# A decoder layer on eight cores: query panels between key and value panels, gate rows later, last chunks asked for earlier, ones multiplied in four waits

### What does this kernel compute?

```python
def decoder_layer(x, p, wkv0, shift0, kv_caches, prm):
    h = rmsnorm(x, norm_mix)
    z = h @ w_in
    z_rwkv, z_q, z_k, z_v, z_gate = jnp.split(z, [...], axis=-1)
    rwkv_out, wkv_T, shift_T = rwkv_branch(z_rwkv, shift0, wkv0, ...)   # token shift, low-rank decay and rates,
                                                                       # S = S diag(w) + (S a) b^T + v k^T ; y = S r
    for gi in range(N_GROUPS):                                         # windows 128, 512, 2048; dilations 1, 4, 16
        o, l = dilated_attn(q[:, :, gi], k[:, :, gi], v[:, :, gi], DILATIONS[gi], ...)
        outs.append(o); lses.append(l); new_kv.append(...)
    alpha = jax.nn.softmax(jnp.stack(lses, axis=2), axis=2)
    attn = jnp.einsum('ntgh,ntghe->nthe', alpha, jnp.stack(outs, axis=2))
    gates = jax.nn.sigmoid(z_gate)
    mixed = gates[..., :D_MODEL] * (rwkv_out @ w_branch_rwkv) + gates[..., D_MODEL:] * (attn @ w_branch_attn)
    x = x + mixed @ w_out
    x = x + jnp.square(jax.nn.relu(rmsnorm(x, norm_mlp) @ w_ff1)) @ w_ff2
    x = x + jax.nn.sigmoid(rmsnorm(x, norm_ple) @ w_ple_gate) * (p @ w_ple)
    return x, new_kv, wkv_T, shift_T
```

### Which lines change?

The ten panels stand in another order, with the query panels between the others, so a raw slot goes by the panel's place and a slot of the cut weights by its place among the panels that are cut. The gate rows' product comes behind the products of the second panel; the products use seven PSUM banks in place of eight. VectorE takes the first three products out before it adds the last third's squares. In `rwkv` the store of the shift rows and the first two of the four chunks are issued before the last states are stored. Products of ones by ones are issued on TensorE ahead of four of its waits.

```diff
-PANELS = ("lora", "k2", "v2", "k1", "v1", "k0", "v0", "q0", "q1", "q2")
+def keep_busy(nc, out, ones, n):
+
+    for _ in range(n):
+        nc.tensor.matmul(out[:, 0:P], ones, ones, start=True, stop=True)
+
+PANELS = ("lora", "k2", "v2", "q2", "k1", "q1", "v1", "k0", "q0", "v0")
...
-    jobs.insert(7, (0, "gate", 0, 1, (O0 - 1, T)))
+    jobs.append((0, "gate", 0, 1, (O0 - 1, T)))
...
-        CUT = 7
+        cuts = [i for i, name in enumerate(PANELS) if name[0] != "q"]
+        ordinal_cut = {i: c for c, i in enumerate(cuts)}
+        at_panel = lambda name: panel_jobs[PANELS.index(name)]
+        gate_job, BANKS = panel_jobs[0][-1], 7
...
-        part = lambda t, i: wide(t, i % 2)[:, :, 0:AW if i else P]
-        bank = lambda n: psum[:, n % 8, :]
+        part = lambda t, i: wide(t, (i if t is raw else ordinal_cut[i]) % 2)[:, :, 0:AW if i else P]
+        bank = lambda n: psum[:, n % BANKS, :]
...
                 for i in range(2, len(PANELS)):
                     if used_raw[i - 2]:
                         sp.wait_ge(full, used_raw[i - 2][-1] + 1)
-                    sp.wait_ge(cut_low, min(i - 1, CUT))
+                    if i - 2 in ordinal_cut:
+                        sp.wait_ge(cut_low, ordinal_cut[i - 2] + 1)
                     sp.dma_start(raw[:, i % 2, :], ins["panels"][i]).then_inc(p_in[i % 2], 16)
...
-                    if n in (3, 6, 7):
-                        total(n // 3 - 1 + (n == 7))
-                    if n == 7:
+                    if n in (3, 6, 8):
+                        total({3: 0, 6: 1, 8: 2}[n])
+                    if n == gate_job:
                         pe.wait_ge(tables_in, 32)
                         pe.wait_ge(root, 6)
...
-                    if n >= 8:
-                        evacuated(pe, n - 8)
-                    if n == 15:
-                        pe.wait_ge(token_kept, 1)
-                    if i < CUT and kind not in ("gate", "vs"):
-                        pe.wait_ge(cut_low, i + 1)
+                    if n >= BANKS:
+                        evacuated(pe, n - BANKS)
+                    if kind in ("q", "vs"):
+                        pe.wait_ge(p_in[i % 2], 16 * (i // 2) + 16)
                     elif kind != "gate":
-                        pe.wait_ge(p_in[i % 2], 16 * (i // 2) + 16)
-                    s = i % 2
+                        pe.wait_ge(cut_low, ordinal_cut[i] + 1)
+                    s, c = i % 2, ordinal_cut.get(i, 0) % 2
...
                     if i >= 2:
-                        act.wait_ge(full, used_cut[i - 2][-1] + 1)
+                        act.wait_ge(full, used_cut[cuts[ordinal_cut[i] - 2]][-1] + 1)
...
-                    if n == 7:
+                    if n == 8:
                         roots(2)
...
-                    if n == panel_jobs[0][-1]:
+                    if n == gate_job:
...
-                    if i + 2 < CUT and n == used_cut[i][-1]:
-                        cut(i + 2)
-                    if n == panel_jobs[3][-1]:
+                    if i in ordinal_cut and ordinal_cut[i] + 2 < len(cuts) and n == used_cut[i][-1]:
+                        cut(cuts[ordinal_cut[i] + 2])
+                    if n == at_panel("k1")[-1]:
                         act.wait_ge(lerped, 6)
...
                 lows(2)
+                for n in range(3):
+                    leave(n)
                 adds(2)
...
+        BUSY_BEFORE = {0: (7, 5), 1: (6, 4), 3: (4, 15)}
...
                 def turn(h):
+                    if h == 3:
+                        act_m.wait(pe, ("turned", 2, GR - 2))
+                    if h in BUSY_BEFORE:
+                        bank, n = BUSY_BEFORE[h]
+                        keep_busy(nc, psum[:, bank, :], ones, n)
                     vec_m.wait(pe, ("scaled", h))
...
+                def after_gates(lo, hi):
+                    for i in range(lo, hi):
+                        dst, src, loaded = behind_gates[i]
+                        pe_g.wait(sp, 4 * i + 3)
+                        sp.dma_start(dst, src).then_inc(loaded, 16)
...
+                    if j == PAIRS - 1:
+                        act_w.wait(sp, ("keep_r", UNITS - 1))
+                        sp.dma_start(outs["shift"], shift_sb[:, :, :]).then_inc(prefetched, 16)
+                        after_gates(0, 2)
                     vec_c.wait(sp, ("s", TAILC, u))
                     sp.dma_start(outs["states"][j], ends[:, :, :]).then_inc(stored, 16)
-                for i, (dst, src, loaded) in enumerate(behind_gates):
-                    pe_g.wait(sp, 4 * i + 3)
-                    sp.dma_start(dst, src).then_inc(loaded, 16)
-                act_w.wait(sp, ("keep_r", UNITS - 1))
-                sp.dma_start(outs["shift"], shift_sb[:, :, :]).then_inc(prefetched, 16)
+                after_gates(2, 4)
                 sp.wait_ge(prefetched, 16)
                 sp.wait_ge(stored, 16 * PAIRS)
...
                     if v == 0:
+                        keep_busy(nc, side, cst("ones"), 7)
                         pe.wait_ge(zero, ZEROED)
```

More of the change, by code:

```diff
@@ L288, in _ @@
                         elif kind == "v":
-                            last = split_steps(nc, bank(n)[:, 0:AW], (high[:, k, a:b], low_h[:, k, a:b]), (wide(w_hi, s)[:, k, :], wide(w_lo, s)[:, k, :]), k, k == KT - 1)
+                            last = split_steps(nc, bank(n)[:, 0:AW], (high[:, k, a:b], low_h[:, k, a:b]), (wide(w_hi, c)[:, k, :], wide(w_lo, c)[:, k, :]), k, k == KT - 1)
                         else:
                             at = slice(m * P, m * P + P)
-                            last = split_steps(nc, bank(n)[:, 0:b - a], (wide(w_hi, s)[:, k, at], wide(w_lo, s)[:, k, at]), (high[:, k, a:b], low_h[:, k, a:b]), k, k == KT - 1)
+                            last = split_steps(nc, bank(n)[:, 0:b - a], (wide(w_hi, c)[:, k, at], wide(w_lo, c)[:, k, at]), (high[:, k, a:b], low_h[:, k, a:b]), k, k == KT - 1)
                     last.then_inc(full, 1)
@@ L349, in _ @@
                         elif kind == "v":
-                            if n == panel_jobs[2][1]:
+                            if n == at_panel("v2")[1]:
                                 act.wait_ge(turned, 1)
@@ L353, in _ @@
                                 act.wait_ge(token_kept, 1)
-                            if n == panel_jobs[4][1]:
+                            if n == at_panel("v1")[1]:
                                 act.wait_ge(rinv_kept, 1)
@@ L387, in cut @@
                 def cut(i):
-                    vec.wait_ge(cut_high, i + 1)
+                    vec.wait_ge(cut_high, ordinal_cut[i] + 1)
                     nc.vector.tensor_tensor(part(w_lo, i), part(raw, i), part(w_hi, i).bitcast(F32), ALU.subtract).then_inc(cut_low, 1)
@@ L406, in lows, with leave @@
                         nc.vector.scalar_tensor_tensor(low_h[:, k, a:b], x[:, k, a:b], gain(k), high[:, k, a:b].bitcast(F32), ALU.mult, ALU.subtract).then_inc(low_done, 1)
+                def leave(n):
+                    i, kind, g, m, (a, b) = jobs[n]
+                    if n < 6:
+                        vec.wait_ge(root, 2 * (n // 3) + 2)
+                    vec.wait_ge(full, n + 1)
+                    if n == at_panel("k1")[0]:
+                        vec.wait_ge(lerped, 3)
+                        vec.wait_ge(kept, 1)
+                        vec.wait_ge(rinv_kept, 1)
+                    dst = lora[:, 1 + a:1 + b] if kind == "lora" else keys(g, m)[:, a - (SEQ - KEYS[g]):b - (SEQ - KEYS[g])]
+                    scale = (rinv if i < 2 else rinv_late)[:, a:b]
+                    nc.vector.tensor_tensor(dst, bank(n)[:, 0:b - a], scale, ALU.mult).then_inc(vectored, 1)
                 vec.wait_ge(vecs_in, 16)
@@ L430, in _ @@
                             nc.vector.scalar_tensor_tensor(own[:, k, :], x[:, k, O0 - 1:T], gain(k), rinv[:, O0 - 1:T], ALU.mult, ALU.mult).then_inc(own_kept, 1)
[L431 to L445, removed]
+                    if on_vector[n] and n >= 3:
+                        leave(n)
+                    if i in ordinal_cut and ordinal_cut[i] + 2 < len(cuts) and n == used_cut[i][-1]:
+                        cut(cuts[ordinal_cut[i] + 2])
+                    if n == gate_job:
+                        vec.wait_ge(full, gate_job + 1)
                         nc.vector.memset(q_flat[0], 0.0).then_inc(q_zero, 1)
@@ L457, in _ @@
                             nc.vector.tensor_copy(low_t[:, first:first + 1], fix[:, z:z + 1]).then_inc(lerped, 1)
-                    if n == panel_jobs[5][-1]:
+                    if n == at_panel("k0")[-1]:
                         for j, (r, o) in enumerate(((slice(0, HD), slice(HD, P)), (slice(HD, P), slice(0, HD)))):
@@ L462, in project, with attend @@
     return keys
-def attend(nc, top, psum, keys, vt, vs, q, mask, kc, vc, smask_src, attn, ident, load_first_weights, kv_in, w_raw, w_k, cut_high, cut_low, tables):
+def attend(nc, top, psum, keys, vt, vs, q, mask, kc, vc, smask_src, attn, ident, ones, load_first_weights, kv_in, w_raw, w_k, cut_high, cut_low, tables):
```

(2 more changed lines are left out.)

### What does the profiler show before the change?

The page is one execution under the profiler, slowest core; times in us unless marked ns, Lnnn a source line. Parts: engine busy times, 40 slices in busy tenths (PEclk is TensorE's granted clock), DMA queues, the critical chain, the costliest instruction groups (busy, mean ns, idle before and its releaser), DMA issues. The chain is left out here.

```text
span 1058.7 us, 43673 instructions; the slowest of 8 cores (1043.2 to 1058.7 us)
## 1 busy us (share of the span) xinstructions
PE 967.5 (91%) x19742; PEld 883.7 (83%) x19742; DVE 578.7 (55%) x1647; ACT 428.5 (40%) x941; POOL 48.2 (5%) x59
## 2 busy tenths in 40 slices
PE   2999988799998999998999998999987977999997
PEld 2899965678887888887888887888876977999997
DVE  4741218268776677776677776777763522111003
ACT  4622324475445445454455554555541121311003
POOL 0000000110000000000000000000000000000000
PEclk9999999999999899998999999999997998999999
DMA  8460321201001001001001001000028058999800
GB/s 224 122 207 1 119 74 40 76 28 41 26 7 63 5 3 66 6 7 63 4 7 64 4 7 64 3 27 5 4 76 299 5 192 257 340 338 343 322 18 22
DMA packets 20881, 94.71 MB, mean 89 GB/s; under 512 B 3260, under 2 KB 12488, under 8 KB 14552
## 3 DMA queue, kind: packets, MB, share of 16 engines
q1 hardware_dynamic: 20696, 91.91, 26.1%
HBM read 90.00 MB, written 1.90 MB: 87 GB/s over the span
## 5 line engine op out<-in xcount | busy, mean ns | idle before, releaser
L114 ACT ACT_TABLE_LOAD x57 | 73.1, 1283 | 21.7 <-PEq L837 11.5
L121 PE MATMUL psum<-h_high,rwkv_w_high_v 128*128 128x384 f32 (+1 forms) x192 | 76.5, 398 | 0.0
L121 PE MATMUL psum<-h_high,rwkv_w_high_k 128*128 128x384 f32 (+1 forms) x192 | 74.9, 390 | 1.7 <-PEq L500 1.7
L1486 PE MATMUL psum<-rwkv_Gs,rwkv_XQ 32*32 32x32 f32 x4352 | 59.6, 196 | 11.0 <-issue 10.5
L1486 PE MATMUL psum<-rwkv_X,x 32*32 32x32 f32 x4352 | 59.0, 195 | 9.3 <-issue 8.4
L1486 PEld LDWEIGHTS psum<-rwkv_Gs,rwkv_XQ 32*32 32x32 f32 x4352 | 48.0, 107 | 19.7 <-issue 11.9
L122 PE MATMUL psum<-h_low,rwkv_w_high_v 128*128 128x384 f32 (+1 forms) x192 | 63.1, 329 | 0.0
L123 PE MATMUL psum<-h_high,rwkv_w_low_v 128*128 128x384 f32 (+1 forms) x192 | 63.0, 328 | 0.0
L123 PE MATMUL psum<-h_high,rwkv_w_low_k 128*128 128x384 f32 (+1 forms) x192 | 61.4, 320 | 0.9 <-issue 0.9
L1486 PEld LDWEIGHTS psum<-rwkv_X,x 32*32 32x32 f32 x4352 | 47.6, 106 | 17.0 <-issue 9.2
L122 PE MATMUL psum<-h_low,rwkv_w_high_k 128*128 128x384 f32 (+1 forms) x192 | 61.1, 318 | 0.0
(11 more groups left out here) (333 smaller groups left out, 2546.6 us busy)
## 6 DMA issues: line engine op xcount, KB each, us to landing
gate_tiles<-in_w_ff SPq DMA_DIRECT2D x8, 2048.0 KB, 26.6
end_ring<-in_w_ff SPq DMA_DIRECT2D x6, 2048.0 KB, 23.4
panel_raw<-in_panels SPq DMA_DIRECT2D x9, 1024.0 KB, 7.3
x<-in_w_kv SPq DMA_DIRECT2D x8, 1024.0 KB, 6.6
gate_tiles<-in_w_gates SPq DMA_DIRECT2D x3, 2048.0 KB, 21.4
x<-in_w_r SPq DMA_DIRECT2D x8, 512.0 KB, 8.3
x<-in_w_ff SPq DMA_DIRECT2D x2, 2048.0 KB, 24.4
gate_tiles<-in_w_mix SPq DMA_DIRECT2D x3, 1280.0 KB, 11.2
```

The lines of the kernel that those rows point to most:

```text
L114: self.nc.scalar.preload_act_table_set(name)
L121: nc.tensor.matmul(out, w_hi, x_hi, start=k == 0, stop=False)
L1486: last = nc.tensor.matmul(out[r, c, :], stationary(r, c, g % 2), moving(r, c), start=True, stop=True)
```

### How long did it take before?

| what | before |
|---|---|
| median of 3 runs | 1063.92 us |
| profiled execution | 1060.48 us; span of its slowest core 1058.7 us |
| TensorE matmul busy | 967.5 us (91%) |
| VectorE, ScalarE busy | 578.7 us (55%), 428.5 us (40%) |
| TensorE's longest waits from 720 us on: at L1627, for the block before to end | 11.9 us |
| TensorE granted clock, 50 to 55 us and 55 to 60 us | 0.87, 0.79 |
| the same, 145 to 150 us | 0.66 |
| the same, 880 to 890 us | 0.84 |
| ScalarE: cut of one panel (L301), mean | 1909 ns |
| ScalarE: copies at L363 of a value block, of sample values, of gate rows, mean | 474 ns, 378 ns, 283 ns |
| ScalarE: lora_low (L368), gate_low (L370) | 1149 ns, 392 ns |
| ScalarE: tanh (L376), two copies (L380, L381), a table load | 1067 ns, 1047 ns, 1062 ns, 1283 ns |
| matmuls and weight loads of the value products, 115 to 120 us | 44 in 5 us |

### What did the forecast say?

TensorE was taken to set the end in all stages, the change acting on its gaps; -10 - 12 - 2 + 13 + 8 + 4 + 3 + 1 = +5 us gave 1068 us, range 1047 to 1080.

### Faster or slower?

Change in run time: +0.95%.

The changed kernel takes 1074.83 us (median of 9 runs, 1069.24 to 1110.63). Against the kernel before, run on the same chip (median 1066.50 us of 9 runs), the ratio is 1.0095, 95% interval 1.0061 to 1.0130: a little slower, within 1%, and inside the range that was given. The profiled execution took 1071.73 us, with a span of 1069.9 us on its slowest core, core 5. In some executions the cores of one die are granted a lower clock, and the ratio and its interval leave these out, while the medians and ranges here are over all runs.

The account below looks back on a forecast made before the run.

Parts of the forecast that it names:

- ScalarE's order makes TensorE stall: Projections: ScalarE, cutting in program order, waits for k1's and k0's late panels; TensorE stalls about 13 us and about 8 us.
- What the change takes out of the projections: Projections: TensorE's waits for the last query panel (3.9 us) and last roots (2.5 us) go, with clock near 10 us.
- all three gaps: Projections: clock lost behind the two stalls and the stores' tail, about 3 us.
- The tail of the stores: End of projections: key and value stores follow the last value panel, so their landing shows, about 4 us with 12 issues.
- The boundary before the last stage: End of recurrence: issuing the shift store early returns about 10.5 us of TensorE idle time and 1.5 us of clock.
- The ones were to save 2 us: TensorE's waits: products of ones by ones may save 2 us.
- Traffic of the early chunks beside the recurrence: Recurrence: gate and chunk loads that collide with it cost 1 us.

### Why was the prediction right in its outcome, and where its sum was off?

The main cause of the slowdown is the new order of the panels, which puts late loads into the middle of ScalarE's order. With the panels in their old order and all else of the change kept, the kernel took 1043.67 us, 0.980 of the kernel before (1065.0 us beside it), against a ratio of 1.0095 for the whole change. With the panels interleaved and only two cuts (the rounding of a panel into a high part and a remainder) moved behind the copy that TensorE waits for, it took 1050.02 us, or 0.986.

- **ScalarE's order makes TensorE stall: right, its size a little high.** The forecast was that ScalarE would stand before the cut of k1, and later of k0, while the copy of the sample values, which TensorE needs for the third value product, waits behind that cut: 13 us and 8 us. Measured, as means of the 8 cores, 10.2 us for the first, which is the longer on every core, and 7.1 us for the other, 17.2 us together. On core 5 the panel of k1 landed 17.7 us after the mask was asked for (56.8 to 74.5 us), as forecast (18 us); TensorE had 10.8 us of products left from there (to 67.6 us) and not 9, so the first stall was shorter. The Trainium skill, "PSUM — Partial Sum Buffer", section "Engine vs sequencer instructions", says that the queues of ScalarE and VectorE are strict FIFO; the trace agrees, since moving the two cuts alone took the waits of 17.2 us away while ScalarE went on waiting 21.3 us for panels.
- **What the change takes out of the projections: right.** About 10 us of old gaps and their clock were to go. With only the two cuts moved, the stalls are gone and the tail is not, and the projections took 128.7 us against 131.6 us in the kernel before; without the tail's 7.4 us (8.3 less 0.9) 10.3 us have gone. Of these 4.5 us had gone with the panels in their old order too (127.1 us), where TensorE's wait for the last roots of the norm (2.5 us before) is away and the one for a query panel's load (3.2 us on core 5) stays. The stalls (17.2 us) and the tail (7.4 us) less 10.3 us leave 4.4 of the 18.7 us of growth, and by this balance that is the clock behind the two stalls; 3 us had been forecast behind all three gaps.
- **The tail of the stores: the step that put it at 4 us was mis-sized.** The tail is TensorE's wait at the end of the projections, until the stores of keys and values have landed. The prediction counted the landing, 2.3 us, and little for the issues. Measured: TensorE waits 8.3 us, mean of 8 cores, where it waited 0.9 us. The stores of keys and values stand behind the last value panel; twelve issues, about 0.4 us each, take 6.0 us on SyncE with the gaps between them (164.1 to 170.1 us), and the landing only 1.0 us more.
- **The boundary before the last stage: right.** The store of the shift rows and two of the four chunks of weights are issued earlier, and this was to return 12 us, 10.5 us of idle time and 1.5 us of clock. The gap fell from 11.8 to 1.2 us and the last stage from 180.0 to 178.4 us, 12.2 us in all. With the old order of SyncE put back the gap is 11.3 us again and the kernel takes 1084.31 us, ratio 1.0187. Whether the store or the chunks had to move was not separated.
- **The ones were to save 2 us: wrong here.** Products of ones by ones fill four of TensorE's waits, three of them in attention. The stretch from the first scores to the recurrence's first decay product grew by 1.3 us. Without the ones it is only 0.5 us longer still (62.4 against 61.9 us on cores 0 to 3, one execution). The step failed because it took the stretch alone: attention now begins behind the tail, with a granted clock of 0.50 and then 0.74 over its first 8 us, and that takes more than the ones return. Where the stalls are away and the tail is not, as with the two cuts moved, the stretch is 61.7 us; where the tail is away too, as with the old order of the panels, it is 59.3 us, against 60.7 us before.
- **Traffic of the early chunks beside the recurrence was put at 1 us: too low, as far as the runs show.** The mean of the recurrence is 651.9 us in the changed kernel, 648.9 us with the chunks late again and 649.4 us in the kernel before. The three runs that differ from the changed kernel elsewhere and keep the early chunks have 653.2 to 654.0 us. All four are above both, but the cores of one execution differ by 10 to 20 us, so a cost of 2.5 to 3 us is likely and not shown.

The sum forecast was +5 us; the stretches give 18.7 + 1.3 + 2.5 - 10.6 - 1.6 = +10.3 us. The 5 us between them are the ones (3.3 us apart) and the traffic (1.5 us); in the projections the errors cancelled by luck (+18 us forecast with the clock, +18.7 us measured), too much for the stalls and too little for the tail and the clock. The forecast of 1068 us, in a range of 1047 to 1080 us and with "within 1%" as the likeliest case, held 1074.83 us.

### What carries over to other kernels?

Ask of every wait on a load what stands behind it in that engine's order: an off-path engine that waits early for a late panel holds up the short copies that the busy engine needs next, and moving the wait behind those copies, with the loads in the same order, took the kernel from 1074.83 to 1050.02 us here. When loads are put in a new order, follow the issuing engine's list through the slots, the waits and what else shares the queue, down to the stores that the order pushes to the end of a stage. A change of several parts can hold a gain and a larger loss at once: here the early shift store and chunks together were worth 9.5 us (1084.31 us without them).

### What was not expected of the hardware?

Issuing is a cost of its own when it is exposed: SyncE's records show 0.33 to 0.43 us for each of these twelve small stores, so they took 6.0 us to issue with the gaps between them, six times as long as the last one then took to land (1.0 us). The Trainium skill, "DMA: Bandwidth & Descriptors", section "Anatomy of one DMA — SWDGE (gpsimd) path", puts the sequencer's dispatch on that path at about 50 ns and most of a DMA's fixed cost of about 2 us at its completion. These stores are issued from SyncE and not on that path, and here the issues outweigh the landing.

TensorE also stands still beside bulk loads whose data it does not need. The first early chunk (1280 KB) is asked for at 845.4 us on core 5; TensorE's first product behind the stop, and its window behind that:

```profile
853.60 0.64 PE L1514 MATMUL psum<-rwkv_X,x 32*32 32x32 f32 x28 [2.82 <-issue]
855.00:860.00 5.00, 5.00 (x96) 4.64 (x96) 1.62 (x6) 0.28 (x1) 0.00 (x0) 0.50 0.01 3
```

The wait has no releaser in the view. On all 8 cores such a stop of 1.6 to 2.8 us begins 5.2 to 5.5 us after the chunk is asked for; with the chunks late again no core stands for more than 0.7 us there. The DMA records show what TensorE was waiting for. A queue of its own brings instructions (loads, MB, share of the 16 DMA engines):

```profile
q8 instruction: 156, 2.56, 1.0%
```

That is one load of 16 KB for some 254 of TensorE's 39,608 products and weight loads, so the loads fit TensorE's list. On core 5 the load ahead of the stop starts at 851.3 us, 7.6 us after the one before it, and TensorE goes on 2.3 us later. Over the six kept profiles there are 446 stops above 0.5 us without a releaser in the recurrence, and each ends 2.1 to 3.3 us after the start of such a load. The loads follow one another in 4.3 to 4.5 us (medians of each run), but in 6.5 to 6.7 us where other DMA traffic moves more than 150 GB/s. So the trace has TensorE waiting for its next instructions, which come late beside bulk loads. No run tested this by itself. Without the ones the chunk is asked for at the same place of the list and no core stops there: a load of instructions had started 0.6 to 1.2 us ahead of the chunk and the next one followed within 6.0 us, where in the changed kernel it was 1.2 to 2.4 us and up to 7.6 us.
